# Gathers from two expert tables issued alternately one by one, in place of two and two

**Profiler page.** The page is one execution under the profiler, slowest core; times in us unless marked ns, Lnnn a source line. Parts: engine busy times, 40 slices in busy tenths (PEclk is TensorE's granted clock), DMA queues, the critical chain, the costliest instruction groups (busy, mean ns, idle before and its releaser), DMA issues.

```text
span 3307.4 us, 28333 instructions
## 1 busy us (share of the span) xinstructions
PE 2343.5 (71%) x9328; PEld 987.8 (30%) x9328; DVE 2057.0 (62%) x4506; ACT 710.4 (21%) x1955; POOL 2311.0 (70%) x2197
## 2 busy tenths in 40 slices
PE   7787875677556787677746788787874667665677
PEld 3763232133110244333400245453430011111111
DVE  8949678678854643556984553555797465445441
ACT  4641111110100113531100122662110011101111
POOL 7507776777777766777777776676777777777763
PEclk9898888788778898788968889888887888887788
DMA  3059999999999999999989999998998999999995
GB/s 117 26 190 331 404 408 405 365 407 407 376 361 410 404 405 404 393 382 405 404 320 409 408 404 403 355 351 323 406 406 319 409 404 402 398 409 409 409 384 203
DMA packets 361716, 1201.84 MB, mean 363 GB/s; under 512 B 34913, under 2 KB 44641, under 8 KB 361569
## 3 DMA queue, kind: packets, MB, share of 16 engines
q0 software_dynamic: 294912, 1073.87, 83.3%
q1 hardware_dynamic: 66080, 124.05, 10.0%
q10 hardware_dynamic: 576, 2.10, 0.2%
HBM read 1197.79 MB, written 2.10 MB: 363 GB/s over the span
## 4 chain that ended last, share of the span: by engine, by line
POOL 34%; PE 23%; DMA 16%; DVE 13%; issue 12%; ACT 2%; SPq 0%; POOLq 0%; DVEq 0%
POOL arena L1862 32%; DMA arena<-in_peer_v,arena 13%; PE ps L459 10%; PE ps L705 7%; DVE arena L1569 4%; DMA arena<-in_peer_u,arena 3%; PE ps L376 2%; DVE arena L1125 2%; PE ps L623 2%; POOL arena L1800 1%; DMA wring<-in_w_kv 1%; DVE arena L1457 1%; POOL arena L1793 1%; DVE arena L1394 0%; DVE arena L1406 0%
## 5 line engine op out<-in xcount | busy, mean ns | idle before, releaser
L1569 DVE CUSTOM_DVE_ANT_0 arena<-arena,h 128x1024 f32<-128x1024 f32 x1024 | 1235.0, 1224 | 928.2 <-DMA arena<-in_peer_u,arena 913.8
L705 PE MATMUL ps<-arena 128*32 128x512 f32 x4096 | 1251.3, 781 | 711.0 <-DMA arena<-in_peer_v,arena 610.3
L1862 POOL DMA_INDIRECT arena<-in_peer_v,arena x1024 | 1094.1, 1068 | 461.5 <-issue 276.4
L1862 POOL DMA_INDIRECT arena<-in_peer_u,arena x1024 | 1112.2, 1086 | 429.6 <-issue 303.4
L705 PEld LDWEIGHTS ps<-arena 128*32 128x32 f32 x4096 | 213.5, 125 | 1622.7 <-DMA arena<-in_peer_v,arena 1020.6
L1057 ACT ACTIVATE arena<-hot,arena 128x32 f32<-128x32 f32 x1024 | 242.9, 310 | 619.2 <-PE ps L705 618.2
L459 PE MATMUL ps<-arena,wring 128*128 128x256 f32 (+1 forms) x1536 | 327.8, 371 | 6.9 <-issue 6.9
L459 PE MATMUL ps<-wring,arena 128*128 128x512 f32 x704 | 317.3, 607 | 5.9 <-issue 4.2
L459 PEld LDWEIGHTS ps<-arena,wring 128*128 128x128 f32 x1536 | 273.2, 194 | 95.7 <-issue 63.8
L925 ACT COPY arena<-ps 128x256 f32<-128x256 f32 (+2 forms) x152 | 63.0, 428 | 692.3 <-PE ps L459 615.2
L459 PEld LDWEIGHTS ps<-wring,arena 128*128 128x128 f32 x704 | 134.0, 194 | 189.3 <-issue 185.9
(11 more groups left out here) (199 smaller groups left out, 1880.3 us busy)
## 6 DMA issues: line engine op xcount, KB each, us to landing
wring<-in_peer_w_q SPq DMA_DIRECT2D x16, 2048.0 KB, 19.5
arena<-in_peer_u,arena POOLq DMA_INDIRECT x1024, 9.2
arena<-in_peer_v,arena POOLq DMA_INDIRECT x1024, 9.2
wring<-in_w_kv SPq DMA_DIRECT2D x8, 2048.0 KB, 19.0
wring<-in_ple_gate SPq DMA_DIRECT2D x6, 2048.0 KB, 19.7
wring<-in_w_glu SPq DMA_DIRECT2D x4, 2048.0 KB, 13.3
arena<-in_peer_w_q SPq DMA_DIRECT2D x4, 2048.0 KB, 14.4
wring<-in_w_q SPq DMA_DIRECT2D x4, 2048.0 KB, 20.4
```

The costliest lines, as they stand in the source:

```text
L705: i = pe.matmul(ps[CHUNK * r:CHUNK * r + CHUNK, 6 + n0, :], spot[q], v_ring[q][:, n0 * HALF:(n0 + 1) * HALF], start=(g == 0), stop=(g == G ...
L1569: dve.tensor_tensor_reduce(u_ring[q], u_ring[q], hb(b % TB), 1.0, 0.0, ALU.mult, ALU.add, actv[k % 2][:, n % CHUNK:n % CHUNK + 1]).then_in ...
L1862: pool.indirect_dma_start(ring[n % RING], None, table, bass.IndirectOffsetOnAxis(index[:, c:c + 1], 0)).then_inc(landed[n % RING], 16)
```

**Starting point.**

| | before |
|---|---|
| time, median of 3 | 3314.66 us |
| profiled execution | 3309.09 us, its span 3307.4 us |
| busy: TensorE, VectorE, GpSimd | 2343.5, 2057.0, 2311.0 us |
| gathers issued (U; V) | 1024, from 242.6 us; 1024, from 318.1 us |
| read from memory | 1197.79 MB, 363 GB/s over the span |
| median from issue to landing of a gather | 9.2 us |

**Computes.**

```python
def block(args):                       # xb: 128 tokens; ib: their 8 x 16 expert numbers; gb: softmax gates
    xb, ib, gb = args
    act = jnp.einsum('td,thkd->thk', xb, u_tab[ib]).astype(jnp.float32)
    wgt = (gb * jax.nn.gelu(act)).astype(xb.dtype)
    return jnp.einsum('thk,thkd->td', wgt, v_tab[ib])
...
for i in range(DEPTH):                 # DEPTH = 2
    mix = s5_mixer(h, ...) if i < N_A_LAYERS else stick_breaking_mixer(h, ...)
    h = layer_norm(ALPHA * h + mix, ln_mix_g[i], ln_mix_b[i])
    ffn = peer_ffn(h, peer_w_q[i], peer_k1[i], peer_k2[i], peer_u[i], peer_v[i])
    h = layer_norm(ALPHA * h + ffn, ln_ffn_g[i], ln_ffn_b[i])
    h = h + jax.nn.sigmoid(h @ ple_gate[i]) * (p[i] @ ple_w[i])
```

**Patch.** GpSimd's loop issues one U gather and then the V gather 40 behind it, in place of two U gathers and then two V gathers. The gathers, their waits and the distance of 40 are the same.

```diff
-            for n0 in range(0, DEPTH * TB * SLOTS + 4 * LAG, 2):
-                for n in (n0, n0 + 1):
+            for n0 in range(DEPTH * TB * SLOTS + 4 * LAG):
+                for n in (n0,):
                     if n < DEPTH * TB * SLOTS:
...
                         fetch(u_ring, a["peer_u"][:, :], u_in, s["u_used"], n, idx)
-                for n in (n0 - 4 * LAG, n0 + 1 - 4 * LAG):
+                for n in (n0 - 4 * LAG,):
                     if n >= 0:
```

**Effect.** Change in run time: +1.3%.

The changed kernel takes 3362.16 us (median of 9 runs, 3347.94 to 3366.54), against 3314.72 us before in the same comparison (10 runs): a ratio of 1.0133, with a 95% interval of 1.0116 to 1.0151, or 47.4 us more. The profiled execution took 3358.72 us, its span is 3357.0 us.

A forecast was written before the change was run, and what follows sets the result against it. It took the gather stage to be bound by GpSimd's issuing and the transfers at nearly the same pace; with issuing and gaps fixed, about 12 x 1.24 = 15 us of added cost at the waits gave 3328 us, range 3297 to 3366.

The forecast's parts named there:

- The step that held: Gather stage: gathers keep number, size and target; only the order inside pairs moves; GpSimd is held mostly at a four's first V row.
- GpSimd's wait for VectorE to free a U row: Gather stage: should stay at 48.4 us, since the same gathers stand ahead of a four's first U row in both orders.
- The direction itself: Whole kernel: slower by over 0.3% at chance 0.43, within 0.3% at 0.37, faster by over 0.3% at 0.20.
- The step that failed: GpSimd's waits for TensorE: one transfer less in flight costs up to 1.24 us where the queue runs dry, about 15 us altogether.
- 25 to 30 long waits: Estimated long ones among GpSimd's 121 waits for TensorE (186.0 us), half of them in slices dropping to 319 to 365 GB/s.
- stated upper bound of 37: Cost of the missing gather at GpSimd's waits for TensorE: at most 30 x 1.24 = 37 us.
- where the queue still holds work this costs nothing: Transfer queue during GpSimd's waits: one transfer less in flight costs 0 with work queued, up to 1.24 us where dry.
- the sum: GpSimd's gather stage: issuing and gaps fixed, only the two waits can move, adding about 15 us, at most 37 us.
- The term that was taken as fixed: GpSimd's issuing of V and U gathers, 1094.1 + 1112.2 us, should stay because the gathers' number, size and target stay.
- The way to the faster side: Even arrival of U and V rows reduces VectorE's and TensorE's bunching: time about 3272 us; faster by over 0.3% had chance 0.20.

**Why the direction was right and the size wrong.**

**What made it slower.** With one by one, one U gather fewer has been issued when GpSimd is held at the first V row of a four (the V buffers come free in fours), so fewer gathers are on their way, and the transfer engines run low more often. Fewer than three gathers were under way for 1329 us of the gather stage in place of 943, counted from issues and finished packets. Of the packets that began then, 4.9% were slow, over 180 ns, and of the others 0.3% (5.0 and 0.2% before): no transfer got slower by the new order itself, but 42% of the packets began on so low a queue in place of 29.5%. In GpSimd's account of the stage, the wait for TensorE grew from 186.0 to 225.2 us, 39.2 of 48.1 us. A second part is the issues: 18.8 us longer, nearly all in issues that begin during a VectorE reduction.

That the order is the cause was shown from both sides. Two and two with the V gathers first, so two U gathers fewer ahead at that point (and two V gathers more ahead of the first U row of a four), took 53.3 us more than the kernel before. One by one with V moved one gather further behind, so one U gather more ahead than in the changed kernel, brought the wait back to 186.7 us and took away 21 of the 47 us. Four and four, with two U gathers more than before at that point and nothing taken from the other side, cut the wait to 147.3 us and the time to 3283.49 us, 27.4 below before. What is not shown is how the 47 us divide between the gather that is missing and the finer grain with its longer issues.

**The step that held.** The prediction said that number and size of the gathers stay, that the order at the waits matters, that the four V rows come free together, and that the first of them is where GpSimd is stuck. Of the 225.2 us, 208.2 stand there. It also said that GpSimd's wait for VectorE to free a U row stays (48.4 to 43.5 us). The direction itself was a weak call: a chance of 0.43 for slower, 0.37 for no change.

**The step that failed: a missing gather costs only where the queue is dry.** The prediction priced the missing gather at 1.24 us (one issue) for half of 25 to 30 long waits, 15 us, and gave 3328 us. GpSimd's wait for TensorE grew by 39.2 us, over twice that and just past the stated upper bound of 37; the kernel lost 47.4. What failed is the assumption that "where the queue still holds work this costs nothing". The gathers under way when the first V row is issued fell from 4.26 to 3.73 on average, and not in the rows with a long wait alone: 4.33 to 3.66 where GpSimd had been held for over 1.24 us, 4.25 to 3.74 at the others. A queue that still holds one or two gathers is not free of cost: it is there that the slow packets are. All in all the transfer loss (the time with few packets under way, and the excess of the slow packets) rose by 46.7 us.

Why the queue does not fill again between two waits is an estimate from the rows: an unhindered issue takes 1.24 us and a transfer about 1.29, so GpSimd regains at best 0.05 us a gather, and with the prolonged issues it took (2206.3 + 579.8) / 2048 = 1.36 us a gather before, more than the transfer. The depth at the first V row is no full measure either: with one by one and V one gather further behind it was 3.78, hardly above the changed kernel, while the time with fewer than three gathers under way fell from 1329 to 1109 us.

The measured 3362 us lie inside the stated range of 3297 to 3366, but above what the sum allows (3314.66 + 37 = 3352). That the range held is luck in part: it covered a term that the sum held fixed.

**The term that was taken as fixed.** The prediction held that GpSimd's issuing stays. It grew from 2206.3 to 2225.1 us. With VectorE's reductions cut to half length in both orders, the issues of the two lie 6.3 us apart and the kernels 23.8 us. This halves the loss, but does not price the issues alone, since the shorter reductions also kept the queue fuller (fewer than three gathers under way for 493 and 670 us). Why one by one places its issues earlier into the reductions is open; the one-by-one kernels with V 41 and 43 behind in place of 40 show it more strongly (2243.3 and 2261.0 us).

**The way to the faster side** would have been that evenly arriving rows keep VectorE and TensorE from bunching, which would take half of GpSimd's 48.4 us and a tenth of its 186.0 us of waiting. These went to 43.5 and 225.2. VectorE's own wait for U rows did not fall but rose, from 913.8 to 1002.1 us, and TensorE's weight loads waited 1163.8 us for V rows in place of 1020.6: both were short of data. The rows, before and then after:

```profile
PEld ps L705 <- DMA arena<-in_peer_v,arena: 1020.6, 494, 9.1
DVE arena L1569 <- DMA arena<-in_peer_u,arena: 913.8, 382, 10.0
...
PEld ps L705 <- DMA arena<-in_peer_v,arena: 1163.8, 482, 7.3
DVE arena L1569 <- DMA arena<-in_peer_u,arena: 1002.1, 623, 8.9
```

**Not the clock.** The mean granted TensorE clock was 0.843 before and 0.829 after, but the one-by-one kernel with half reductions ran at 0.830 and took 36.6 us less than before; the matmuls of the V rows took 781 ns before and 783 after.

**What to carry to other kernels.**

When one in-order engine issues transfers into two rings, look at where it gets held, and count how many transfers of the other ring it has issued by then. Here it paid to make the grain of the issue equal to the grain in which the V buffers come free, fours, with the U gathers of a round first: four and four was 27 us faster than two and two, one by one 47 us slower. The grain is not enough: two and two with the V gathers first was 53 us slower. A longer distance between the two rings is no substitute, since it takes from one wait what it gives the other: of the one-by-one kernels the one with V 41 behind was 26 us slower than before, the one with 43 behind 69. Where the issue takes about as long as the transfer, price every such wait, and not only those that empty the queue: here one packet in twenty was slow where fewer than three gathers were under way. And before a term is held fixed, ask what else sets it: the issues of GpSimd depended on what VectorE was doing when they began.

**What the runs showed of the hardware.**

A gather's issue on GpSimd was prolonged by some VectorE instructions and not by others. In all traces together, issues that began with over 0.15 us of a 128x1024 reduction left (4500 of them, two inputs in SBUF) took 0.34 us more on average; beside a 128x2048 tensor_tensor with both inputs in SBUF it was 1.16 us (230 issues). Beside a 128x2048 tensor_reduce (85 issues), a MAX8, or a 128x896 scalar_tensor_tensor with one input in PSUM (74 issues), the excess was 0.00 us. A prolonged issue ended about 0.81 us after the VectorE instruction did. Two inputs in SBUF are not the whole rule: a 128x1024 tensor_scalar with one tensor input prolonged issues by 0.32 us (125 of them), and beside a 128x128 scalar_tensor_tensor with both inputs in SBUF, which began with the issue, there was no excess (40 issues).

The Trainium skill says in "SBUF — State Buffer", section "Who interferes with whom", that a VectorE instruction with two SBUF inputs contends with a GpSimd instruction that reads SBUF. These traces agree in the main, with the excess above; the gather's list of indices lies in SBUF. The same section of the Trainium skill says that in a probe a tensor_tensor did not stall DMA, and infers as the reason that it takes only the shared read interface, while the writing of descriptors needs the write interface. For these indirect gathers the measured 1.16 us decides, and they are stalled.

Transfers that started on a nearly empty queue were more often slow. Gather packets of 4 KB took 162 ns in the median before and 161 after. In the kernel before, 3865 of the 77,335 packets that began with fewer than three gathers under way took over 180 ns, against 449 of the other 184,809; after, 5351 of 110,123 against 519 of 152,021. With the change the slow packets rose from 4314 to 5870, and their excess by 29.3 us for each engine (69.7 to 99.0), more than the time with few packets under way (83.1 to 100.5 us, 17.4 more).
